# Expert rows added into the h1 table by their stores, in a mixture-of-experts trunk

### Which function is being tuned?

```python
    top_p = top_p / jnp.sum(top_p, axis=-1, keepdims=True)
    weights = p_gsel[:, None] * top_p
    experts = (g_sel[:, None] * EXPERTS_PER_GROUP + top_i).astype(jnp.int32)
...
    def expert_block(args):
        xblk, e = args
        hid = jax.nn.silu(xblk @ w_gate[e]) * (xblk @ w_up[e])
        return hid @ w_down[e]

    yb = lax.map(expert_block, (xb, block_e)).reshape(n_rows, d)
    y = jax.ops.segment_sum(yb * row_w[:, None].astype(yb.dtype), row_tok, num_segments=t + 1)[:t]
...
        h = h + hierarchical_moe(rms_norm(h, norm2_g[l]), ...)
    return rms_norm(h, final_g)
```

### What was edited?

The list `ids` holds two numbers for each place, the pair's number and its routing weight (the weight is written by the router's steps into `tokw` and scattered with the number). In the expert part both columns are transposed, `yw` holds the weights by block, and the copies out of PSUM multiply by them. The store adds its rows to the h1 table in DRAM. The two choices of a token lie in different blocks, so each store waits until the one before has landed: one semaphore `y_st` takes the place of four. The last stage loads the 32 h1 tiles, in pairs, after the last store, into buffers of their own, squares, normalizes and stores them; its output stores are issued by SyncE in place of GpSimd. No h1 tile is loaded ahead.

```diff
-    ids = nc.dram_tensor("ids", [NE * TOK // 128, 128], F32)
-    ytok = nc.dram_tensor("ytok", [2 * TOK, D], F32)
+    ids = nc.dram_tensor("ids", [NE * TOK // 128, 256], F32)
...
-                        e.indirect_dma_start(out=ids.ap().rearrange("a (b c) -> (a b) c", c=1), out_offset=bass.IndirectOffsetOnAxis(ap=dst_i[:, k, m:m + 1], axis=0),
-                                             in_=tokv[:, k, m:m + 1], in_offset=None).then_inc(s["scat"], 16)
+                        e.indirect_dma_start(out=ids.ap().rearrange("a (b c) -> (a b) c", c=2), out_offset=bass.IndirectOffsetOnAxis(ap=dst_i[:, k, m:m + 1], axis=0),
+                                             in_=tokw[:, k, m, :], in_offset=None).then_inc(s["scat"], 16)
...
         def sync_b(e):
             e.dma_start(out=fg_b[:], in_=bass.AP(final_g, 0, [[0, 128], [1, 1024]])).then_inc(s["ld_fg"], 16)
-            for ti in range(NHP):
-                e.dma_start(out=hc[ti][:], in_=h1buf.ap()[ti * 128:(ti + 1) * 128, :]).then_inc(s["ld_hp"], 16)
...
             e.wait_ge(s["Y_pe"], 2 * NBLK)
-            for ti in range(NHP, NHC):
-                load_h(ti)
-            all_y_stored(e)
+            e.wait_ge(s["y_st"], 16 * NBLK)
+            for i in range(NT // 2):
+                e.dma_start(out=hc2[i][:], in_=h1buf.ap()[i * 256:(i + 1) * 256, :].rearrange("(t p) d -> p t d", p=128)).then_inc(s[f"ld_h{i}"], 16)
             for ti in range(NT):
-                e.wait_ge(s["c_y"], max(0, 2 * (ti - NYC + 1)))
-                for k in range(2):
-                    e.dma_start(out=yc[ti % NYC][k][:], in_=ytok.ap()[k * TOK + ti * 128:k * TOK + (ti + 1) * 128, :]).then_inc(s[f"ld_y{ti % NYC}"], 16)
-                if ti >= 6 and ti + NHC - 6 < NT:
-                    load_h(ti + NHC - 6)
+                e.wait_ge(s["c_out"], ti + 1)
+                e.dma_start(out=out.ap()[ti * 128:(ti + 1) * 128, :], in_=hc[ti]).then_inc(s["out_st"], 16)
+            e.wait_ge(s["out_st"], 16 * NT)
...
             def store_y(t):
                 b = block_of(t)
                 e.wait_ge(s["y_a"], t + 1)
                 e.wait_ge(s["y_b"], t + 1)
-                e.indirect_dma_start(out=ytok.ap(), out_offset=bass.IndirectOffsetOnAxis(ap=y_i[:, b:b + 1], axis=0), in_=ysb[t % NYS][:], in_offset=None,
-                                     bounds_check=ybnd, oob_is_err=False).then_inc(s[f"y_st{t % NYS}"], 16)
+                e.wait_ge(s["y_st"], 16 * t)
+                e.indirect_dma_start(out=h1buf.ap(), out_offset=bass.IndirectOffsetOnAxis(ap=y_i[:, b:b + 1], axis=0), in_=ysb[t % NYS][:], in_offset=None,
+                                     bounds_check=ybnd, oob_is_err=False, compute_op=ALU.add).then_inc(s["y_st"], 16)
...
             def y_copy(t):
                 e.wait_ge(s["Y_pe"], 2 * t + 1)
-                e.wait_ge(s[f"y_st{t % NYS}"], 16 * (t // NYS))
-                e.copy(out=ysb[t % NYS][:, 0:512], in_=pf[4][:]).then_inc(s["y_a"], 1)
+                e.wait_ge(s["plan_x"], 3)
+                e.wait_ge(s["y_st"], 16 * max(0, t - NYS + 1))
+                e.mul(ysb[t % NYS][:, 0:512], pf[4][:], yw[:, block_of(t):block_of(t) + 1]).then_inc(s["y_a"], 1)
...
-                e.tensor_copy(out=ysb[t % NYS][:, 512:1024], in_=pf[5][:]).then_inc(s["y_b"], 1)
+                e.wait_ge(s["plan_x"], 3)
+                e.tensor_scalar(out=ysb[t % NYS][:, 512:1024], in0=pf[5][:], scalar1=yw[:, block_of(t):block_of(t) + 1], scalar2=None, op0=ALU.mult).then_inc(s["y_b"], 1)
...
-                e.scalar_tensor_tensor(out=h, in0=yc[ti % NYC][0][:], scalar=pw[:, ti, 2:3], in1=h, op0=ALU.mult, op1=ALU.add).then_inc(s["c_y"], 1)
-                e.wait_ge(s["c_y"], 2 * ti + 1)
-                e.scalar_tensor_tensor(out=h, in0=yc[ti % NYC][1][:], scalar=pw[:, ti, 3:4], in1=h, op0=ALU.mult, op1=ALU.add).then_inc(s["c_y"], 1)
```

More of the change, by code:

```diff
@@ L31 @@
 C32 Csb G_pe H_pe L_pe M_pe N_pe O_pe S_pe U_pe Up_pe V_pe Y_pe bsp c_eps c_out c_rs c_sq c_y cnt_pe conv den eps fg g1 g_exp g_pe gate
-gb_pe gocol gt gu gv h1 h1_st0 h1_st1 h1_st2 hT_pe h_rs h_sq halo hid hidT idsT_pe kcast kt_pe ktm ld_const ld_fg ld_g1 ld_h0 ld_h1 ld_hp
-ld_hx ld_ids ld_r0 ld_r1 ld_r2 ld_s0 ld_s1 ld_d0 ld_d1 ld_d2 ld_d3 ld_w0 ld_w1 ld_w2 ld_w3 ld_wsp ld_x0 ld_x1 ld_x2 ld_xs0 ld_xs1 ld_xs2 ld_xs3 ld_xs4 ld_xs5 ld_y0
-ld_y1 ld_y2 ld_y3 ld_y4 ld_y5 ld_y6 ld_y7 lg m_e nqa og out_st0 out_st1 out_st2 out_st3 plan plan_row plan_w plan_x q_halo q_pe q_tap qh_pe
+gb_pe gocol gt gu gv h1 h1_st0 h1_st1 h1_st2 hT_pe h_rs h_sq halo hid hidT idsT_pe kcast kt_pe ktm ld_const ld_fg ld_g1
+ld_ids ld_r0 ld_r1 ld_r2 ld_s0 ld_s1 ld_d0 ld_d1 ld_d2 ld_d3 ld_w0 ld_w1 ld_w2 ld_w3 ld_wsp ld_x0 ld_x1 ld_x2 ld_xs0 ld_xs1 ld_xs2 ld_xs3 ld_xs4 ld_xs5
+lg m_e nqa og out_st plan plan_row plan_w plan_x q_halo q_pe q_tap qh_pe
 qk r_ex r_pe route scat setup_b setup_dve setup_pool sg smask spl sq ssy u_pe v_pe v_rs v_sq ve vn w wcast wconv0 wconv1 wconv2 wconv3
-woffT_pe wspT wspT_pe wsp_mask x2 x2T x2T_pe x2_st0 x2_st1 xT xT_pe x_rs x_sq xn xsT xsT_pe y yT yT_pe y_a y_b y_rs y_st0 y_st1 y_st2 y_st3
+woffT_pe wspT wspT_pe wsp_mask x2 x2T x2T_pe x2_st0 x2_st1 xT xT_pe x_rs x_sq xn xsT xsT_pe y yT yT_pe y_a y_b y_rs y_st
 zero_st zeroed
-""".split()
+""".split() + [f"ld_h{i}" for i in range(TOK // 256)]
 GATE = ["gsb", "a_tm", "cum", "tot", "amax"] + ["mst"] * 12 + ["rwd0", "rhs_g", "rhs_d", "gb", "e0", "dn0"]
@@ L102, in build @@
         mhalf = sb([128, 12], F32, "mhalf")
-        pw = sb([128, NT, 4], F32, "pw")
         stA = contextlib.ExitStack()
@@ L205, in build @@
         dst_i = sa([128, 2, NT], I32, "dst_i")
-        tokv = sa([128, 2, NT], F32, "tokv")
+        tokw = sa([128, 2, NT, 2], F32, "tokw")
         stage = h1b[0:2]
@@ L297, in sync_a @@
             e.wait_ge(s["zeroed"], 1)
-            e.dma_start(out=ids.ap().rearrange("(p a) b -> p (a b)", p=128), in_=ids_f[:]).then_inc(s["zero_st"], 16)
+            for i in range(2):
+                e.dma_start(out=ids.ap().rearrange("(p a) b -> p (a b)", p=128)[:, 1024 * i:1024 * (i + 1)], in_=ids_f[:]).then_inc(s["zero_st"], 16)
             for t in range(3, 12):
@@ L346, in pool_a @@
             e.iota(e4096[:], [[TOK, 32]], base=0, channel_multiplier=0, allow_small_or_imprecise_dtypes=True).then_inc(s["setup_pool"], 1)
-            e.iota(tokv[:], [[TOK, 2], [128, NT]], base=0, channel_multiplier=1, allow_small_or_imprecise_dtypes=True).then_inc(s["setup_pool"], 1)
+            e.iota(tokw[:, :, :, 0], [[TOK, 2], [128, NT]], base=0, channel_multiplier=1, allow_small_or_imprecise_dtypes=True).then_inc(s["setup_pool"], 1)
             e.wait_ge(s["setup_pool"], SETUP_POOL)
@@ L371, in scatter_ids @@
                     for k in range(2):
-                        e.indirect_dma_start(out=ids.ap().rearrange("a (b c) -> (a b) c", c=1), out_offset=bass.IndirectOffsetOnAxis(ap=dst_i[:, k, m:m + 1], axis=0),
-                                             in_=tokv[:, k, m:m + 1], in_offset=None).then_inc(s["scat"], 16)
+                        e.indirect_dma_start(out=ids.ap().rearrange("a (b c) -> (a b) c", c=2), out_offset=bass.IndirectOffsetOnAxis(ap=dst_i[:, k, m:m + 1], axis=0),
+                                             in_=tokw[:, k, m, :], in_offset=None).then_inc(s["scat"], 16)
             for t in range(11):
                 x_rs(t)
-            e.wait_ge(s["zero_st"], 16)
+            e.wait_ge(s["zero_st"], 32)
             n = 0
@@ L1112, in route_weights @@
                 at("r_pz")
-                e.reciprocal(out=pw[:, m:m + 4, 2], in_=rp[:, :, 0]).then_inc(s["route"], 1)
+                e.reciprocal(out=tokw[:, 0, m:m + 4, 1], in_=rp[:, :, 0]).then_inc(s["route"], 1)
                 at("r_w1")
-                e.tensor_tensor(out=pw[:, m:m + 4, 3], in0=pw[:, m:m + 4, 2], in1=rex[:, :, 4], op=ALU.mult).then_inc(s["route"], 1)
+                e.tensor_tensor(out=tokw[:, 1, m:m + 4, 1], in0=tokw[:, 0, m:m + 4, 1], in1=rex[:, :, 4], op=ALU.mult).then_inc(s["route"], 1)
             def route_places(g):
@@ L1256, in build @@
         NYS = 4
-        NHP = 14
         fg_b = sbb([128, 1024], F32, "fg_b")
-        hp = [sbb([128, 1024], F32, f"hp{i}") for i in range(NHP)]
         p128 = sbb([128, 1], F32, "p128")
@@ L1268, in build @@
         woff_i = sbb([128, 128], I32, "woff_i")
-        idt = sbb([128, 128], F32, "idt")
+        idt = sbb([128, 128, 2], F32, "idt")
+        yw = sbb([128, 128], F32, "yw")
         xf = sbb([128, 3, 128], F32, "xf")
@@ L1272, in build @@
         y_i = sbb([128, 128], I32, "y_i")
-        fs = sbb([128, 2], F32, "fs")
+        fs = sbb([128, NT], F32, "fs")
         xs = [sbb([128, 1024], BF16, f"xs{i}") for i in range(NXS)]
@@ L1284, in build @@
         stC = contextlib.ExitStack()
[L1285 to L1289, removed]
+        hc2 = [sb([128, 2, 1024], F32, f"hc{i}", stC) for i in range(NT // 2)]
+        junk_c = [junk, sb([128, 1024], BF16, "junk_c", stC)]
+        hc = [hc2[ti // 2][:, ti % 2, :] for ti in range(NT)]
```

(36 more changed lines are left out.)

### What does the profiler show before the change?

The page is one execution under the profiler, slowest core; times in us unless marked ns, Lnnn a source line. Parts: engine busy times, 40 slices in busy tenths (PEclk is TensorE's granted clock), DMA queues, the critical chain, the costliest instruction groups (busy, mean ns, idle before and its releaser), DMA issues. The chain is left out here.

```text
span 2463.1 us, 36932 instructions; the slowest of 8 cores (2360.2 to 2463.1 us)
## 1 busy us (share of the span) xinstructions
PE 1552.5 (63%) x9878; PEld 779.0 (32%) x9878; DVE 1122.0 (46%) x2610; ACT 912.7 (37%) x1562; POOL 788.3 (32%) x1016
## 2 busy tenths in 40 slices
PE   0576767688765768576765504887778878787000
PEld 0343333344432434233333202333333434343000
DVE  1466655677754656566654320222212222222567
ACT  3456564556532545344433201222222222222112
POOL 1111110223231323223133133545444545453325
PEclk9888887899987888888888756989988999999555
DMA  6256665565776686866799429869998686685997
GB/s 162 81 118 139 138 158 122 129 133 134 138 112 69 118 106 110 84 105 96 93 98 135 65 82 278 232 197 236 256 241 223 167 219 165 180 220 174 311 323 302
DMA packets 112534, 397.07 MB, mean 161 GB/s; under 512 B 43756, under 2 KB 44805, under 8 KB 101584
## 3 DMA queue, kind: packets, MB, share of 16 engines
q0 software_dynamic: 59424, 249.49, 48.1%
q1 hardware_dynamic: 43696, 120.06, 17.2%
q10 hardware_dynamic: 9216, 25.17, 6.3%
HBM read 677.16 MB, written 159.42 MB: 340 GB/s over the span
## 5 line engine op out<-in xcount | busy, mean ns | idle before, releaser
L1432 PE MATMUL pf<-wgu,xsT 128*128 128x512 bf16 x760 | 203.6, 416 | 132.1 <-DMA wgu<-wgu_bf,woff_i 67.0
L961 DVE SCALAR_TENSOR_TENSOR cacc<-pre,cw,cacc 128x512 f32<-128x512 f32 x288 | 216.4, 751 | 23.0 <-issue 2.3
L1458 PE MATMUL pf<-wdn,hidT 128*128 128x512 bf16 x760 | 188.6, 393 | 26.1 <-DVE hidT L1572 21.8
L427 PE MATMUL pf<-xT,wqk 128*128 128x512 bf16 x768 | 195.5, 400 | 9.7 <-issue 7.8
L1484 ACT COPY xsT<-ptr 128x1024 bf16<-128x1024 bf16 x95 | 96.2, 1012 | 281.3 <-PE ptr L1421 189.9
L1360 POOL DMA_INDIRECT wdn<-w_dn,woff_i x95 | 94.3, 992 | 305.7 <-PE pf L1458 229.4
L1440 PE MATMUL pf<-wgu,xsT 128*128 128x512 bf16 x760 | 184.8, 387 | 0.0
L353 POOL TENSOR_SCALAR ssh<-ssh 128x1 f32<-128x1 f32 x32 | 7.2, 225 | 528.0 <-ACT junk_h L807 528.0
L1572 DVE COPY hidT<-ptr 128x512 bf16<-128x512 bf16 x95 | 40.2, 424 | 279.9 <-PE ptr L1447 205.3
L579 PE MATMUL pf<-wout,yT 128*128 128x512 bf16 x512 | 141.3, 438 | 41.5 <-ACT yT L786 27.3
L1479 ACT ACTIVATE eg<-pf 128x512 f32<-128x512 f32 x95 | 56.7, 597 | 292.0 <-PE pf L1432 240.6
(11 more groups left out here) (261 smaller groups left out, 3302.2 us busy)
## 6 DMA issues: line engine op xcount, KB each, us to landing
wgu_bf<-w_gu POOLq DMA_DIRECT2D x128, 512.0 KB
yc<-ytok SPq DMA_DIRECT2D x64, 512.0 KB, 18.8
xb<-x_pre SPq DMA_DIRECT2D x32, 512.0 KB, 6.0
xb<-x_main SPq DMA_DIRECT2D x32, 512.0 KB, 4.8
h1b<-x_main SPq DMA_DIRECT2D x32, 512.0 KB
h1buf<-h1b ACTq DMA_DIRECT2D x32, 512.0 KB
hp<-h1buf SPq DMA_DIRECT2D x24, 512.0 KB, 13.7
out<-hp POOLq DMA_DIRECT2D x24, 512.0 KB, 8.2
```

The source lines that it names most:

```text
L427: ins = e.matmul(out=Bq[k % 2][:], lhsT=wqk[:, kc, ch * 128:(ch + 1) * 128], rhs=xT[h % 3][:, kc, :], start=(kc == 0), stop=(kc == 7))
L961: e.scalar_tensor_tensor(out=ca[:], in0=p[:, t:t + 512], scalar=cw[:, t, ch:ch + 1], in1=ca[:], op0=ALU.mult, op1=ALU.add).then_inc(s["con ...
L1432: ins = e.matmul(out=pf[w][:], lhsT=xsT[w][:, kc, :], rhs=wb[:, kc * 1024:kc * 1024 + 512], start=(kc == 0), stop=(kc == 7))
L1458: ins = e.matmul(out=pf[4 + hf][:], lhsT=hidT[t % 2][:, fc * 128:(fc + 1) * 128], rhs=wb[:, fc * 1024 + hf * 512:fc * 1024 + (hf + 1) * 51 ...
```

### How long did it take before?

| | before |
|---|---|
| time, median of 3 runs | 2415.34 us (2412.42 to 2464.39) |
| span of the profiled execution (slowest core) | 2463.1 us |
| spans of the eight cores in it | 2360.2 to 2463.1 us |
| first to last store of expert rows | 1516.5 to 2269.2 us |
| last stage, from its first `ytok` load | 2279.1 us to the end |
| busy over the span: PE, VectorE, ScalarE, GpSimd | 63%, 46%, 37%, 32% |
| GpSimd's software DMA queue, share of the 16 DMA engines | 48.1% |

### Faster or slower?

Run time went up by 2.2%.

The changed kernel takes 2458.0 us (median of 4 runs, 2446.52 to 2463.34), the kernel before 2435.5 us in the same comparison (median of 4 runs, 2412.42 to 2464.39). The recorded ratio is 1.0224 with a 95% interval of 1.0161 to 1.0287: slower, clear of the noise, but whether by more than 2% is open. The difference is small, but it is one between large ones: the table splits the profiled executions into four stretches, each the mean of the eight cores, in us: up to the issue of the expert part's first weights, from there to the first store of expert rows, from the first to the last such store, and from there to the end.

What follows compares the result with a forecast made beforehand. The prediction took the last stage as bound by transfers and the expert stage as having no single limit until each store's landing sets its period. Sum: 2415 + 179 - 75 = 2519 us, range 2340 to 2690 us.

Steps and rivals of the forecast that it cites:

- the cause it named: Expert stage: GpSimd holds its next store, and behind it the next gather and weights, until the last store has landed.
- The price of the expert part: Expert stage: a block's period becomes 9.9 us, one traced store's landing, instead of 8.0 us; 179 us more over 94.
- The last stage: Last stage, bound by transfers: without ytok tiles, 33.6 MB at 315 GB/s; 109 us instead of 184, 75 us less.
- The multiplications: Expert stage: multiplications replace copies of the same size and cost nothing.
- The other side: Expert stage: lone store lands under 8.0 us, waits vanish, only 75 us count: 2340 us; chance of faster 0.30.

### Why was the prediction partly right?

The prediction was 2519 us (2415 + 179 - 75), slower, with a range of 2340 to 2690 us; measured were 2458.0 us against 2435.5 us. The direction and the cause it named are right; it left out one term of 80 us. Without that term the changed kernel loses 93 us on the mean core (201.5 - 90.7 - 17.7), where 104 us were forecast.

**What made the kernel slower, the main cause.** Each store of expert rows now adds to a table in memory and is waited for before GpSimd may issue the next store, and behind it the next gather and weights. First to last store went from 738.1 to 939.6 us (mean of the eight cores), 201.5 us more. With the adding taken out of the changed kernel and all its waits kept, this was 816.9 us. So adding inside the wait costs 123 us, and 79 us are left for the wait and whatever else the change does to this stretch. Each put by itself into the kernel before gave the same picture: with the wait alone 839 us, 101 us more, and with the adding alone and four stores in flight 818 us, 80 us more. So the wait costs 80 to 100 us, and neither would do it alone: the adding costs 80 us where landings are hidden and 123 us where they are waited for. In the changed kernel GpSimd idled for 383.5 us on core 0 until landings, in 74 of 95 turns; with a plain store for 278.2 us, in 35.

**The price of the expert part.** The prediction took 9.9 us, the one landing that the trace showed, as the new period of a block in place of 8.0 us: 94 x 1.9 = 179 us. The measured period is 939.6 / 94 = 10.0 us, and the cost 201.5 us. The size is right, but partly by luck: that 9.9 us was measured beside eight loads of 512 KB that are gone, and the last store of the changed kernel, alone, was waited out in 6.9 us. The period is the mean of turns with a quick landing and turns with a slow one (one of 14.3 us stood on the chain). The prediction had named the weight loads in the same queue and the reading that adding needs, but had no price of their own for them; the adding is 123 us of the 201.5. The Trainium skill, in "DMA: Bandwidth & Descriptors", section "Anatomy of one DMA — SWDGE (gpsimd) path", fits such a transfer by about 2.0 us plus its bytes over 436 GB/s; an estimate from that for 512 KB is 3.2 us. The median landing was 7.0 us on core 0 of the changed kernel, and 4.0 us there with a plain store in place of the adding one; these decide.

**The need for the wait.** The two rows of a token come from different blocks and are added to the same row of the table. The page "DMA: Bandwidth & Descriptors" of the Trainium skill, section "Rules for kernel authors", says that an accumulate reads its destination and writes it later, that nothing holds the bytes in between, and that one should wait for the earlier transfer's semaphore. No run here shows it, as none added two transfers to the same rows without the wait.

**The last stage.** The prediction had 184 us before and 109 us after, 75 us less, from 33.6 MB at 315 GB/s. From the last store to the end it fell from 194.3 to 103.6 us, 90.7 us less. Two parts were mis-sized: the rate rose to 360 GB/s, and the last store's landing, which counts here too, came sooner (6.9 us in place of 9.9).

**The step that failed: the sum had no term for the first part.** It was built of two stages and took all that is ahead of them as unchanged; the list that carries the weights was not priced. But the first weights of the expert part were issued at 1337.2 us in place of 1417.0 us, 79.8 us earlier. It is mostly the list's doing: the kernel before with the wider list alone issued them at 1365 us, and took 2406 us against 2474 us of the kernel before on that chip; the changed kernel with the narrow list issued them at 1407 us and took 2541 us. With 8-byte places and only 4 bytes of each written, the kernel before had 1363 us. No execution with the narrow list issued them before 1407 us, and none with 8-byte places after 1365 us. So the distance of the places in memory, or the size of the list, counts, and the size of a write doesn't. With the close places the transfers beside the scatter are slower: a packet of the queue that stores h1 and norm rows took 356 to 374 ns in the three executions with the narrow list and 246 to 284 ns in the four with 8-byte places (mean of the eight cores), and on core 4 the same 19.14 MB of these rows kept the DMA engines for 143 us before and for 92 us after. The landing of an h1 store on that core, 24.7 us before and 8.2 us after, is a weaker sign: the kernel before with only the wait added, which has the narrow list, had 7.1 us there, too. Why memory behaves so was not measured; that writes of several engines meet in one stretch of memory is an argument only. The wider list alone gained 52 us and its removal from the changed kernel cost 70 us; up to 28 us of the 80 may thus be from something else or from chance between executions.

**A smaller one.** From the first weights to the first store it took 36.6 us in place of 54.3. The fourteen h1 loads that stood beside these first weights are gone, which would explain it, but it was not isolated. The executions with these loads had 49.9 to 55.7 us, those without them 36.6 to 43.4 us.

**The multiplications.** The prediction let them cost nothing. VectorE's half went from 691 to 750 ns a block; VectorE was not what the expert part waited for, so the step holds.

**The other side as the prediction put it** (the lone store lands within 8.0 us, the waits vanish, and only the last stage's gain counts, 2340 us) did not happen even without the adding. With plain stores the changed kernel took 2415 us against 2474 us of the kernel before on that chip (medians, two runs of the first only), but the store still had to be waited for in 35 turns of core 0, and first to last store was 79 us longer than before. What made up for it were 66 us less in the first part and 93 us less in the last stage (mean core); the forecast had only a gain of the second kind.

All terms: -79.8 - 17.7 + 201.5 - 90.7 = +13.3 us for the mean core in the two profiled executions; the medians of the slowest core differ by 22.5 us, and the ratio of 1.0224 stands for some 54 us (0.0224 x 2415).

### What carries over to other kernels?

Where each transfer must wait for the one before, price the landing behind everything that shares its queue, and price an accumulating store apart from a plain one: here the wait cost 80 to 100 us for 95 stores, and adding in it 123 us more. Merging two tables into one by adding is paid by this chain, and the 91 us that it saved in the last stage, bound by bytes, was less than half of the price. And price the small by-products of a change too: a list with its places twice as far apart was worth 52 to 70 us of the first part by itself, about as much as the whole difference that was measured, and would have been worth having without the rest.

### What was not expected of the hardware?

- Beside the scattering of 8192 numbers to a list of 4-byte places, a packet of the h1 and norm stores took 356 to 374 ns, against 246 to 284 ns with places 8 bytes apart; at 8 bytes' distance the first part was 52 to 70 us shorter, whether 4 or 8 bytes of a place were written. The cause in the memory is open.
- A packet of 4096 bytes on the software queue took 328 ns (median) in the expert part when most were adding ones, against 159 ns for plain ones, about double; and issuing an adding store kept GpSimd for 1.61 us in place of 1.01 us.
- The adding alone, with four stores in flight, raised the software queue's share of the DMA engines from 82.0% to 95.2% over the same 600 us, while its bytes fell from 126.04 to 119.96 MB.
